# A streaming encoder step on eight cores: fresh PSUM banks for each quarter of the down-projection

### What does this kernel compute?

```python
def merge(y_conv, y_attn, g_conv, g_attn, w_out):
    return jnp.concatenate([rms_norm(y_conv, g_conv), rms_norm(y_attn, g_attn)], axis=-1) @ w_out

def sq_relu_mlp(x, w_up, w_down):
    h = jax.nn.relu(x @ w_up)
    return (h * h) @ w_down
...
        yc, ya, kw, vw, mk, mv, cs = prompt_mixer(rms_norm(hp, norm_mix[l]), w_in[l], conv_w[l], attn_sinks[l], rel_bias_table)
        hp = hp + merge(yc, ya, norm_conv_out[l], norm_attn_out[l], w_out[l])
        hp = hp + sq_relu_mlp(rms_norm(hp, norm_mlp[l]), w_up[l], w_down[l])
...
    y_prompt = rms_norm(hp, norm_final)[:, N_META:]
```

### What was edited?

Before, the down-projection takes its two banks once for each super-tile, keeps them through the four quarters and puts them back after the last one. After, it puts them back at the end of the list after each quarter, and the first group of the next quarter takes the two entries that then stand first. The lookup that the scheduler makes of a group's bank (`ibank`) no longer takes banks itself. Nothing else is changed: the groups, their matmuls and their additions are the same.

```diff
             def ibank(b):
-                pick()
-                return [r_bank[pair[b // 2]]]
+                return [r_bank[pair[b // 2] if pair else dense[b // 2]]]
 
             def down(q, fo, b):
                 pick()
...
-                if q == 3 and fo == 3 and b == 3:
+                if fo == 3 and b == 3:
                     dense.extend(pair)
+                    pair.clear()
```

### What did one profiled run look like?

The page is one execution under the profiler, slowest core; times in us unless marked ns, Lnnn a source line. Parts: engine busy times, 40 slices in busy tenths (PEclk is TensorE's granted clock), DMA queues, the critical chain, the costliest instruction groups (busy, mean ns, idle before and its releaser), DMA issues.

```text
span 3029.9 us, 74057 instructions; the slowest of 8 cores (3003.1 to 3029.9 us)
## 1 busy us (share of the span) xinstructions
PE 2747.4 (91%) x20388; PEld 1879.3 (62%) x20388; DVE 1462.4 (48%) x3022; ACT 1403.2 (46%) x3543; POOL 337.2 (11%) x639
## 2 busy tenths in 40 slices
PE   0547889999999999999999999999999999999998
PEld 0423665757666675767567575757667576666757
DVE  1743554636364463726355363635546363644611
ACT  2335336264554627354453636445362645445260
POOL 4101101010101101010101101010010101011010
PEclk9878999999999999999999999999999999999999
DMA  9578955454636546464645646463655646464553
GB/s 247 107 127 144 149 153 142 120 184 109 202 100 181 135 118 192 103 197 107 195 105 138 182 110 181 110 203 100 168 145 114 189 107 199 99 186 132 122 159 109
DMA packets 391145, 444.62 MB, mean 147 GB/s; under 512 B 300152, under 2 KB 301552, under 8 KB 390736
## 3 DMA queue, kind: packets, MB, share of 16 engines
q0 software_dynamic: 82816, 299.05, 35.4%
q1 hardware_dynamic: 307920, 140.84, 21.0%
HBM read 352.71 MB, written 51.74 MB: 133 GB/s over the span
## 4 chain that ended last, share of the span: by engine, by line
PE 82%; DMA 6%; DVE 5%; ACT 2%; issue 2%; SPq 2%; DVEq 0%; ACTq 0%; POOLq 0%
PE p_bank L1077 28%; PE p_bank L1127 26%; PE p_bank L663 15%; PE p_bank L973 6%; PE p_bank L936 3%; PE p_bank L884 2%; DMA s_h1nT<-s_xsb 2%; DMA s_xsT<-s_xsb 2%; DMA s_ring<-wup_s 1%; DMA s_PT<-s_Pn 1%; PE p_bank L705 1%; DVE s_xsb L625 1%; DVE s_xh L977 1%; DVE s_xh L1134 1%; SPq L534 1%
## 5 line engine op out<-in xcount | busy, mean ns | idle before, releaser
L1127 PE MATMUL p_bank<-s_ring,s_hidT 128*128 128x256 bf16 x8192 | 964.5, 273 | 48.6 <-DVE s_xh L1134 40.2
L1077 PE MATMUL p_bank<-s_h1nT,s_ring 128*128 128x512 bf16 x4096 | 927.8, 382 | 56.2 <-DMA s_h1nT<-s_xsb 34.6
L1127 PEld LDWEIGHTS p_bank<-s_ring,s_hidT 128*128 128x128 bf16 x8192 | 794.4, 98 | 194.7 <-issue 61.0
L1077 PEld LDWEIGHTS p_bank<-s_h1nT,s_ring 128*128 128x128 bf16 x4096 | 397.1, 98 | 518.8 <-issue 84.4
L663 PE MATMUL p_bank<-s_xsT,s_WIN 128*128 128x256 bf16 (+1 forms) x4488 | 533.5, 272 | 22.6 <-DMA s_xsT<-s_xsb 22.6
L663 PEld LDWEIGHTS p_bank<-s_xsT,s_WIN 128*128 128x128 bf16 x4488 | 434.0, 99 | 118.8 <-issue 26.0
L1061 ACT ACTIVATE p_bank<-p_bank 128x512 f32<-128x512 f32 x528 | 304.0, 576 | 97.6 <-PE p_bank L1077 73.1
L1062 ACT ACTIVATE s_hidT<-p_bank 128x512 bf16<-128x512 f32 x512 | 305.8, 597 | 47.9 <-ACT p_bank L1061 1.1
L898 ACT ACTIVATE s_Sb<-s_Sb,s_st 128x273 f32<-128x273 f32 (+1 forms) x528 | 269.0, 512 | 99.1 <-DVE s_st L890 55.6
L1048 POOL DMA_DIRECT2D s_ring<-wdn_s x256 | 136.5, 533 | 1360.2 <-PE p_bank L1127 736.4
L616 ACT ACTIVATE s_xsb<-s_xh 128x1024 bf16<-128x1024 f32 (+2 forms) x130 | 136.7, 1052 | 271.6 <-DVE s_xh L977 192.7
(11 more groups left out here) (120 smaller groups left out, 1763.5 us busy)
## 6 DMA issues: line engine op xcount, KB each, us to landing
s_ring<-wup_s POOLq DMA_DIRECT2D x256, 512.0 KB, 4.7
s_ring<-wdn_s POOLq DMA_DIRECT2D x256, 512.0 KB, 4.1
s_xh<-xp SPq DMA_DIRECT2D x64, 512.0 KB, 7.1
yp<-s_xh SPq DMA_DIRECT2D x64, 512.0 KB, 4.6
wup_s<-wup POOLq DMA_DIRECT2D x16, 512.0 KB, 5.8
wdn_s<-wdn POOLq DMA_DIRECT2D x16, 512.0 KB, 7.2
s_hidT<-win POOLq DMA_DIRECT2D x16, 384.0 KB, 10.8
s_hidT<-wout POOLq DMA_DIRECT2D x8, 512.0 KB, 20.5
```

What stands on the lines that cost most here:

```text
L1077: P.add("pe", lambda e: e.matmul(bt[:], lhsT=wt[:, k, (f % 2) * 128:(f % 2) * 128 + 128], rhs=h1nT[:, k, :], start=(k == 0), stop=(k == 7) ...
L1127: P.add("pe", lambda e: e.matmul(o, lhsT=hidT[:, f, 128 * b:128 * b + 128], rhs=wt[:, k, :], start=(f == 0 and b % 2 == 0), stop=(f == 31 ...
```

### How long did it take before?

| what | value |
|---|---|
| profiled execution, time | 3031.48 us |
| profiled execution, span of the slowest core | 3029.9 us |
| spans of the 8 cores | 3003.1 to 3029.9 us |
| TensorE (PE) matmul busy | 2747.4 us, 91% |
| VectorE (DVE) busy | 1462.4 us, 48% |
| ScalarE (ACT) busy | 1403.2 us, 46% |
| PE's share of the chain that ended last | 82% |
| down-projection matmuls (L1127) | 964.5 us |
| up-projection matmuls (L1077) | 927.8 us |
| in-projection matmuls (L663) | 533.5 us |

### What did the forecast say?

TensorE was taken to bound the kernel, busy for 91% of the span. The sum 35 + 8 - 15 = 28 us less, from about 3035, gave 3008 us, range 2985 to 3040 with 8 chances in 10.

### Did it help?

Run time stayed within half a per cent, down by 0.36%.

The changed kernel took 3033.44 us in the median of 20 runs, the kernel before 3042.40 us in the median of 20. The ratio is 0.9964 with a 95% interval of 0.9951 to 0.9977, about 11 us less. The prediction had 27 us less (3008 from 3035): right in its direction, and more than twice too large. The medians count every execution, while the ratios and this profile are of executions in which neither die ran at a lower granted clock than the other.

A forecast was written before the change was run, and what follows sets the result against it.

The forecast's parts named there:

- waits on the additions that go: Down-projection: a new quarter's wait on the previous quarter's additions, 40.2 us over 23 waits, loses an estimated 35 us.
- time at work that goes (the slow matmuls): TensorE matmuls after long down-projection pauses cost one to two us extra; if six or so are that long, 8 us.
- waits that come back elsewhere: Earlier arrival at the up-projection's wait for transposed activations (34.6 us), and the newly dealt program order: 15 us for both.
- The strongest way to the other side: In-projection groups behind late additions delay the next tile's attention; the transposed-activation wait doubles and more: 3060 us.

### Why was the prediction right in direction and too large?

The prediction was a sum: 35 us of the down-projection's waits on its additions go, 8 us of slow matmuls behind long waits go with them, and 15 us come back, together 28 us less. Here it stands beside what the traces of one execution each give, in means of the eight cores. Waits are all the waits of TensorE (256.5 us before, 244.8 us with the change, 237.6 us with the old order of every engine and only the banks of the change); time at work is the rest of the span.

| term, us | predicted | the change | old order, fresh banks |
|---|---|---|---|
| waits on the additions that go | 35 | 40.0 | 40.0 |
| time at work that goes (the slow matmuls) | 8 | 0.6 | 10.6 |
| waits that come back elsewhere | 15 | 28.2 | 21.1 |
| the span is shorter by | 28 | 12.4 | 29.5 |

**The removed wait was right.** With fresh banks for each quarter no wait on the additions is left. It was even a little more than the 35 us predicted.

**The step that failed is the 15 us that come back, and with it the 8 us of slow matmuls.** 28.2 us came back, and only 0.6 us of the slow matmuls went. The main cause of the measured outcome is the order of the program: with the old order and the same banks the kernel took 0.9909 (0.9878 to 0.9939) of the kernel before, about the 28 us predicted, and with the new order 0.9964 (0.9951 to 0.9977), about 11 us; the two intervals do not touch. The order is fixed when the program is built, by a scheduler that reckons with the banks; with other banks it dealt all groups anew. The new order leaves 64 and 40 down-projection matmuls in turn behind the last out-projection group of a super-tile, where there had been 64 and 88. From that group to the landing of the transposed activations it takes some 10 us whatever TensorE does: with 40 matmuls left the up-projection began 11.35 us after the group, 5.96 us of them a wait; with 88 it began after 10.47 us without a wait. So the waits before the first matmul of an up-projection grew from 35.1 to 69.9 us in the mean of the cores. This alone is more than the 15 us allowed; in part it took the place of other waits, as those of the out-projection (16.5 us before, 7.9 us after).

Two more runs show that it is the order. With the new order and the old pair of banks, the long wait was there as well (70.9 us on core 0, beside 47.3 us on the additions). And with the banks of the change and an order dealt with 6 us instead of 10 us for a transposing DMA in the scheduler's cost estimates, 88 matmuls stood behind the last out-projection group of nearly every super-tile, the wait for the transposed activations fell from 68.1 to 10.3 us on core 5, and the kernel took 0.9742 (0.9699 to 0.9785).

Where the new order costs most, beside the old order with the same banks, is the first super-tile. It has no down-projection matmul at all behind its last out-projection group, so that TensorE waits three times in a row: before the sum of squares of the attention output (L947), within the out-projection (L973) and before the up-projection (L1077, core 2 of the changed kernel).

```profile
408.12 0.25 PE L947 MATMUL p_bank<-s_ones_col,s_ysq 128*128 128x1 bf16 x4 [5.42 <-ACT s_ysq L940]
...
413.16 1.02 PE L973 MATMUL p_bank<-s_WOUT,s_ycT 128*128 128x512 bf16 x4 [1.51 <-DVE s_xh L977]
...
422.51 7.81 PE L1077 MATMUL p_bank<-s_h1nT,s_ring 128*128 128x512 bf16 x22 [7.46 <-DMA s_h1nT<-s_xsb]
```

From the first in-projection group of a prompt tile behind the first up-projection to the second up-projection the changed kernel took 155.4 us in the mean and at least 148.5 us on any core; the kernel before took 146.5 and at least 142.6, and the old order with fresh banks 144.4 and at least 141.0. That is 11 of the 17 us between the mean spans of the two forms of the change. Over twelve later super-tiles the kernel before took 2098.7 us, the change 2079.7 and the old order 2076.4: there both forms gain about 20 us, where the waits on the additions had been 31.9 us, and the old order is ahead by 3 us only. The new order waits longer before the up-projections there (45.2 us, 16.6 before), the old order at the out-projection and the in-projection (29.8 us together, 11.9 before).

**Even in the old order half of the wait came back.** 21.1 us is more than the 15 us allowed too, and not where they were expected: with the old order and fresh banks the wait for the transposed activations stayed as it was (34.7 us on core 5, 34.6 before), while the out-projection waited 23.6 us for its own PSUM banks, against 12.8 us before, and the in-projection 10.8 us. That the span came out 29.5 us shorter, close to the 28 predicted, is in part luck, for all three terms were larger than in the sum. VectorE empties those banks too, behind the same attention work. The additions were only the first instruction that met its backlog; TensorE, no longer held there, ran on to the next. The Trainium skill, "PSUM — Partial Sum Buffer", section "Engine vs sequencer instructions", says that VectorE's queue is strictly first in, first out. The trace agrees: in the kernel before the additions of 0.95 us began at 1258.11 us directly behind the scaling of the attention's probabilities, and the out-projection's residual adds of 1.60 us followed at 1258.97 us.

**The 8 us for the slow matmuls went back as well.** Long pauses of TensorE were not abolished but moved. In the kernel before, the granted clock was 1.00 in the 5.4 us up to a pause of 2.62 us at the border of two quarters and 0.64 in the 4.8 us behind it. In the changed kernel it is the up-projection that begins slowly: behind its pause of 5.96 us the granted clock was 0.66 for 4 us, that is, part of that time was spent at 1.2 GHz and not at 2.4 GHz. These are the windows of core 2, two of the kernel before, then two of the changed kernel, around 1634 us; the granted clock stands in the column behind POOL's busy time.

```profile
1068.00:1073.40 5.40, 5.40 (x57) 4.39 (x54) 3.98 (x6) 3.79 (x13) 0.53 (x1) 1.00 0.55 136
1076.00:1080.80 4.80, 4.72 (x26) 2.95 (x26) 1.34 (x4) 1.35 (x4) 0.00 (x0) 0.64 0.38 117
```

```profile
1623.50:1628.00 4.50, 4.50 (x41) 3.82 (x39) 2.21 (x4) 2.55 (x6) 0.53 (x1) 1.00 0.34 113
1634.00:1638.00 4.00, 3.97 (x13) 1.55 (x13) 1.14 (x1) 0.77 (x2) 0.00 (x0) 0.66 1.03 388
```

At a granted clock of 0.66, 4 us hold about 1.4 us of lost time, so a wait of 6 us costs more than 6 us. With 6 us for a transposing DMA in the scheduler, where 88 matmuls cover the path and there is no pause, the granted clock was 1.00 in the first 4 us of an up-projection (core 2, from 1442.2 us). Over the whole span the mean granted clock of the eight cores was 0.977 before and 0.972 with the change, but 0.981 with the old order and fresh banks. The Trainium skill, "TensorE: Matmul & The Clock Gate", section "HAM oscillation — how this bites in real kernels", tells of a loop whose wait for a DMA in every round lets every round begin at the low clock; the trace agrees, with 0.66 here.

**The strongest way to the other side named the right wait.** The prediction named a newly dealt order that puts in-projection groups behind the late additions, delays the next tile's attention and so doubles the wait for the transposed activations, and gave it 3060 us. The attention was delayed and the wait did double (34.6 to 68.1 us on core 5), so that fewer matmuls were left to cover a path of fixed length. But it was not the in-projection that came late: from the 7th super-tile to the 14th its last group stands behind 328 and 360 of the 768 MLP matmuls in turn, where it stood behind 400 and 360, while the last attention output stands behind 672 and 696, where it stood behind 672 and 648. And the doubled wait came together with the gain, which outweighed it, instead of ending slower.

What stays open: why the scheduler leaves fewer matmuls with fresh banks. That it reckons 10 us for a transpose which lands after about 4.8 us in the median, and so places the next super-tile's attention too late once its down-projection has become shorter, was argued from its code; the run with 6 us agrees with it and does not prove it. Nor was the kernel before tried with 6 us, so how much of the 78 us needs the fresh banks is not known.

### What carries over to other kernels?

When a program's order is computed from its buffers, a change of buffers is two changes. Keep the old order and change only the buffers, and then the reverse, before judging either. Ahead of a wait for a path of fixed length, count the independent work that is left behind the last instruction that starts it: here 88 matmuls of 0.11 us covered it and 40 did not. And freeing one consumer of a busy engine's queue can hand the wait to the next consumer of the same queue: here 21 of 40 us came back in the old order.

### What was not expected?

A single estimate of the scheduler was worth seven times the change: with 6 us for a transposing DMA in place of 10 us the same instructions took 0.9742 of the time before, and the twelve super-tiles 2026.8 us instead of 2079.7 us. And in one execution four cores ran with a granted clock near 0.81 from 440 to 600 us while TensorE was busy nearly throughout (157.54 of 160 us on core 2), with no pause that would explain it.
